# A reordered state space scan, and norm sums collected in the stages ahead of the norms

## What was changed

In the scan, the widening of the input matrices and that of the output matrices get semaphores of their own. ScalarE widens the inputs and makes angles and tables for tile c+2 before it takes tile c's output. TensorE's work for a tile is split in four (`inputs`, `lags`, `within`, `states`), and `within` of the next tile comes after `inputs` and `lags` of the one behind it. VectorE does `angles` right after it has read the inputs instead of at the end of the tile.

For the norms, the stage ahead collects sums. `output_and_gate` adds the eight tiles into `tmp[3]` on VectorE, and the layer norm multiplies this one tile with the ones. `mixer_output` squares each tile on ScalarE and adds the squares on VectorE in the same way. `combine` of layer 0 squares on ScalarE and sums on TensorE into bank 7. The first norm of the second block still makes its sums itself.

```diff
--- before.py
+++ after.py
@@ -419,6 +419,11 @@
...
                 dve.sem_inc(summed, 1)
+                if m == 1:
+                    step(dve.tensor_tensor(k.tmp[:, 3, :], k.X[:, 0, :], k.X[:, 1, :], ALU.add), wait=False)
+                elif m > 1:
+                    dve.wait_ge(dve_step, step.n - 2)
+                    step(dve.tensor_tensor(k.tmp[:, 3, :], k.tmp[:, 3, :], k.X[:, m, :], ALU.add), wait=False)
             dve.sem_inc(k.weights_used, 3)
@@ -431,9 +436,7 @@
...
         def _(pe):
-            for c in range(DC):
-                last = pe.matmul(k.ps[:, 0, :], k.ones[:, :], k.X[:, c, :], start=(c == 0), stop=(c == DC - 1))
-            last.then_inc(sums, 1)
+            pe.matmul(k.ps[:, 0, :], k.ones[:, :], k.tmp[:, 3, :], start=True, stop=True).then_inc(sums, 1)
             for c in range(DC):
...
@@ -702,7 +705,7 @@
...
-        with k.stage(15) as (block, wide_ready, frac_ready, rounded, angle_ready, table_ready, rho_ready, z_ready, z_read,
+        with k.stage(16) as (block, in_wide, out_wide, frac_ready, rounded, angle_ready, table_ready, rho_ready, z_ready, z_read,
                              lag_ready, lag_copied, products_ready, y_ready, y_read, dve_step, act_step):
...
@@ -718,18 +721,23 @@
...
             def _(act):
-                def widen(c):
+                def widen_in(c):
                     if c >= 2:
                         act.wait_ge(z_ready, c - 1)
+                    for h in range(2):
+                        ins = act.activation(E_wide[:, c % 2, :, h, :], E[:, :, :, 64 * c:64 * c + 64].rearrange("p n a t -> p (n a) t"),
+                                             ACT.Copy, scale=col(k, "ssm_row_half", h))
+                    ins.then_inc(in_wide, 1)
+
+                def widen_out(c):
+                    if c >= 2:
                         act.wait_ge(y_ready, c - 1)
                     for h in range(2):
-                        act.activation(E_wide[:, c % 2, :, h, :], E[:, :, :, 64 * c:64 * c + 64].rearrange("p n a t -> p (n a) t"),
-                                       ACT.Copy, scale=col(k, "ssm_row_half", h))
                         for part in range(2):
...
                                                  ACT.Copy, scale=col(k, "ssm_state_half", h))
-                    ins.then_inc(wide_ready, 1)
+                    ins.then_inc(out_wide, 1)
...
@@ -755,18 +763,22 @@
...
-                widen(0)
+                widen_in(0)
+                widen_out(0)
                 turns(0)
                 tables(0)
-                widen(1)
+                widen_in(1)
                 turns(1)
                 tables(1)
+                widen_out(1)
                 for c in range(DC):
+                    if c + 2 < DC:
+                        widen_in(c + 2)
+                        turns(c + 2)
+                        tables(c + 2)
                     take(c)
                     if c + 2 < DC:
-                        widen(c + 2)
-                        turns(c + 2)
-                        tables(c + 2)
+                        widen_out(c + 2)
                 act.preload_act_table_set(GELU)
...
@@ -779,7 +791,7 @@
...
-                    pe.wait_ge(wide_ready, c + 1)
+                    pe.wait_ge(in_wide, c + 1)
                     if c:
...
@@ -789,6 +801,9 @@
...
                     ins.then_inc(z_ready, 1)
+
+                def lags(c):
+                    pe.wait_ge(out_wide, c + 1)
                     if c >= 2:
...
@@ -797,30 +812,40 @@
...
-                def outputs(c):
-                    y = lambda b, r: k.ps[32 * b:32 * b + 32, 4 + c % 2, NB * r:NB * r + NB]
+                y = lambda c, b, r: k.ps[32 * b:32 * b + 32, 4 + c % 2, NB * r:NB * r + NB]
+
+                def within(c):
                     pe.wait_ge(lag_copied, c + 1)
...
                             for b in range(4):
-                                pe.matmul(y(b, r), lag[32 * b:32 * b + 32, c % 2, r - s_, :], u(c, b, s_),
+                                pe.matmul(y(c, b, r), lag[32 * b:32 * b + 32, c % 2, r - s_, :], u(c, b, s_),
                                           start=(r == 0), stop=False)
+
+                def states(c):
                     pe.wait_ge(products_ready, c + 1)
...
                             for b in range(4):
-                                ins = pe.matmul(y(b, r)[:, 1:NB], O_wide[:, c % 2, part, r + 1, b, :],
+                                ins = pe.matmul(y(c, b, r)[:, 1:NB], O_wide[:, c % 2, part, r + 1, b, :],
                                                 by_tile(prod[2 * part])[:, b, 0:NB - 1], start=False,
...
                 inputs(0)
+                lags(0)
+                inputs(1)
+                within(0)
+                lags(1)
                 for c in range(DC):
+                    states(c)
+                    if c + 2 < DC:
+                        inputs(c + 2)
+                        lags(c + 2)
                     if c + 1 < DC:
-                        inputs(c + 1)
-                    outputs(c)
+                        within(c + 1)
...
@@ -853,6 +878,8 @@
...
                     dve.sem_inc(z_read, 1)
+                    if 1 <= c < DC - 1:
+                        angles(c + 1)
                     step(dve.tensor_tensor(rot[0], rot[0], other[0], ALU.add), wait=False)
...
@@ -867,8 +894,6 @@
...
                     dve.sem_inc(products_ready, 1)
-                    if c + 2 < DC:
-                        angles(c + 2)
                     if c + 1 < DC:
...
@@ -1631,6 +1656,9 @@
...
+    folded = i == 2
+    sums = k.ps[:, 7, :] if l and i == 1 else k.ps[:, 0, :]
+    from_x = not l and i == 1
     with k.stage(5) as (block, squared, summed, deviation, scaled, shifted):
...
@@ -1638,18 +1666,23 @@
...
         def _(pe):
-            for c in range(DC):
-                pe.wait_ge(squared, c + 1)
-                last = pe.matmul(k.ps[:, 0, :], k.ones[:, :], k.B[:, c, :], start=(c == 0), stop=(c == DC - 1))
-            last.then_inc(summed, 1)
+            if folded:
+                pe.matmul(sums, k.ones[:, :], k.tmp[:, 3, :], start=True, stop=True).then_inc(summed, 1)
+            if from_x:
+                for c in range(DC):
+                    pe.wait_ge(squared, c + 1)
+                    last = pe.matmul(sums, k.ones[:, :], k.B[:, c, :], start=(c == 0), stop=(c == DC - 1))
+                last.then_inc(summed, 1)
...
             act.preload_act_table_set(LOG_EXP)
-            for c in range(DC):
-                act.activation(k.B[:, c, :], k.X[:, c, :], ACT.Square).then_inc(squared, 1)
-            act.wait_ge(summed, 1)
-            act.activation(k.tmp[:, 0, :], k.ps[:, 0, :], ACT.Ln, bias=col(k, "eps", 0), scale=1.0 / D)\
+            if from_x:
+                for c in range(DC):
+                    act.activation(k.B[:, c, :], k.X[:, c, :], ACT.Square).then_inc(squared, 1)
+            if from_x or folded:
+                act.wait_ge(summed, 1)
+            act.activation(k.tmp[:, 0, :], sums, ACT.Ln, bias=col(k, "eps", 0), scale=1.0 / D)\
                 .then_inc(deviation, 1)
...
@@ -2327,7 +2360,8 @@
...
     n0 = k.first[f"out_2{l}"]
-    with k.stage(2) as (block, product_ready, dve_step):
+    square, total = k.tmp[:, 0:2, :], k.tmp[:, 3, :]
+    with k.stage(4) as (block, product_ready, mixed, squared, dve_step):
         @block.sync
...
@@ -2338,17 +2372,38 @@
...
                 if m >= 4:
-                    pe.wait_ge(dve_step, m - 3)
+                    pe.wait_ge(mixed, m - 3)
                 accumulate(k, pe, k.ps[:, m % 4, :], n0 + m // 4, m % 4 * P, k.C, DC).then_inc(product_ready, 1)
+
+        @block.scalar
+        def _(act):
+            for m in range(DC):
+                act.wait_ge(mixed, m + 1)
+                if m >= 2:
+                    act.wait_ge(dve_step, m - 1)
+                act.activation(square[:, m % 2, :] if m else total, k.X[:, m, :], ACT.Square).then_inc(squared, 1)
...
             step = Steps(dve, dve_step)
+
+            def fold(m):
+                dve.wait_ge(squared, m + 1)
+                if m:
+                    step(dve.tensor_tensor(total, total, square[:, m % 2, :], ALU.add))
+                else:
+                    dve.sem_inc(dve_step, 1)
+                    step.n += 1
+
             for m in range(DC):
                 dve.wait_ge(product_ready, m + 1)
-                step(dve.scalar_tensor_tensor(k.X[:, m, :], k.ps[:, m % 4, :], mod(k, l, "g1", m), k.X[:, m, :], ALU.mult, ALU.add))
+                dve.scalar_tensor_tensor(k.X[:, m, :], k.ps[:, m % 4, :], mod(k, l, "g1", m), k.X[:, m, :], ALU.mult, ALU.add)\
+                    .then_inc(mixed, 1)
                 if m % 4 == 3:
                     dve.sem_inc(k.weights_used, 1)
+                if m:
+                    fold(m - 1)
+            fold(DC - 1)
@@ -2712,7 +2767,7 @@
...
     fetched = k.rows_fetched
-    with k.stage(3) as (block, mixed, turned, dve_step):
```

(23 more changed lines are left out.)

## The program it belongs to

```python
def layer_norm(h, g, b, eps=LN_EPS):
    h32 = h.astype(jnp.float32)
    mu = h32.mean(-1, keepdims=True)
    var = jnp.square(h32 - mu).mean(-1, keepdims=True)
    return ((h32 - mu) * lax.rsqrt(var + eps) * g.astype(jnp.float32) + b.astype(jnp.float32)).astype(h.dtype)
...
def s5_mixer(x, w_in, ...):
    u, z = jnp.split(x @ w_in, 2, axis=-1)
...
    bu = jnp.einsum("blgh,gph->blgp", ug, b_bar)
    a_seq = jnp.broadcast_to(a_bar, bu.shape)
    states = lax.associative_scan(_ssm_combine, (a_seq, bu), axis=1)[1]
    y = jnp.einsum("blgp,ghp->blgh", states, c_mat).real + d_skip.astype(f32).reshape(SSM_GROUPS, SSM_GROUP) * ug
    y = jax.nn.gelu(y.reshape(bsz, seqlen, D_INNER).astype(x.dtype))
...
# first block, four layers
        r = DN_ALPHA * x + y
        r = r + (p[i] @ ple_proj[i]) * jax.nn.sigmoid(r @ ple_gate[i])
        x = layer_norm(r, ln_g[i], ln_b[i])
...
# second block, two layers
        h = rms_norm(x, norm1_g[l]) * (1 + sc1) + sh1
        x = x + g1 * token_mixer(h, ...)
        h = rms_norm(x, norm2_g[l]) * (1 + sc2) + sh2
        x = x + g2 * hierarchical_moe(h, ...)
```

## Baseline

| | before |
|---|---|
| measured, median of 3 | 4284.96 us (4282.95 to 4286.96) |
| profiled execution, its own time | 4278.93 us |
| span of that execution's trace | 4277.1 us |
| TensorE matmul busy (PE) | 3563.9 us, 83% |
| TensorE weight load busy (PEld, overlaps PE) | 1883.2 us, 44% |
| VectorE busy (DVE) | 1369.3 us, 32% |
| ScalarE busy (ACT) | 725.9 us, 17% |
| GpSimd busy (POOL) | 83.0 us, 2% |
| mean granted TensorE clock | 0.903 of full |
| HBM traffic | 162 GB/s over the span |

### Its profile

The page is one execution under the profiler, slowest core; times in us unless marked ns, Lnnn a source line. Parts: engine busy times, 40 slices in busy tenths (PEclk is TensorE's granted clock), DMA queues, the critical chain, the costliest instruction groups (busy, mean ns, idle before and its releaser), DMA issues. The chain is left out here.

```text
span 4277.1 us, 49489 instructions
## 1 busy us (share of the span) xinstructions
PE 3563.9 (83%) x20384; PEld 1883.2 (44%) x20384; DVE 1369.3 (32%) x2292; ACT 725.9 (17%) x1285; POOL 83.0 (2%) x68
## 2 busy tenths in 40 slices
PE   8998659979968888999788387999968757699996
PEld 3433434434457743444334335454533334455453
DVE  1112650131156611862245812010114484311011
ACT  0002331010133311000340211111114121211110
POOL 0000000000011100000000000000000000000000
PEclk9999879989989989999889588999988967799998
DMA  4221102121130022672102114999970210299996
GB/s 154 79 93 48 40 30 79 64 90 68 54 118 32 33 96 97 235 291 98 61 1 79 40 51 196 428 429 429 429 317 31 79 40 20 103 417 430 428 429 279
DMA packets 130036, 696.67 MB, mean 163 GB/s; under 512 B 13072, under 2 KB 18704, under 8 KB 99664
## 3 DMA queue, kind: packets, MB, share of 16 engines
q1 hardware_dynamic: 110176, 650.13, 37.8%
q10 hardware_dynamic: 17392, 35.85, 2.2%
q0 software_dynamic: 2304, 8.39, 0.6%
HBM read 652.91 MB, written 41.42 MB: 162 GB/s over the span
## 5 line engine op out<-in xcount | busy, mean ns | idle before, releaser
L190 PE MATMUL banks<-work_a,weight_ring 128*128 128x512 f32 x1280 | 567.7, 605 | 61.2 <-PEq L140 37.4
L190 PE MATMUL banks<-residual,weight_ring 128*128 128x512 f32 x1280 | 561.4, 600 | 44.0 <-PEq L140 44.0
L2603 PE MATMUL banks<-weight_ring,work_c 128*64 128x512 f32 x2240 | 493.6, 593 | 26.0 <-DMA weight_ring<-in_w 24.3
L190 PEld LDWEIGHTS banks<-work_a,weight_ring 128*128 128x128 f32 x1280 | 248.0, 195 | 380.3 <-issue 356.7
L190 PEld LDWEIGHTS banks<-residual,weight_ring 128*128 128x128 f32 x1280 | 245.5, 193 | 355.2 <-issue 355.0
L190 PE MATMUL banks<-work_b,weight_ring 128*128 128x512 f32 x768 | 334.3, 592 | 4.9 <-DVE work_b L412 2.9
L2603 PEld LDWEIGHTS banks<-weight_ring,work_c 128*64 128x64 f32 x2240 | 176.6, 137 | 335.1 <-issue 286.8
L2592 PE MATMUL banks<-tmp,work_b 128*128 128x128 f32 x2368 | 277.5, 279 | 34.4 <-DVEq L2685 34.4
L2592 PEld LDWEIGHTS banks<-tmp,work_b 128*128 128x128 f32 x2368 | 270.4, 194 | 63.1 <-DVEq L2685 34.7
L2618 PE MATMUL banks<-weight_ring,tmp 128*64 128x512 f32 x1120 | 248.0, 594 | 29.0 <-ACT tmp L2650 29.0
L2693 DVE TENSOR_TENSOR tmp<-tmp,banks 128x512 f32<-128x512 f32 x35 | 37.9, 1083 | 726.0 <-PE banks L2603 726.0
(11 more groups left out here) (538 smaller groups left out, 3708.9 us busy)
## 6 DMA issues: line engine op xcount, KB each, us to landing
weight_ring<-in_w SPq DMA_DIRECT2D x210, 2048.0 KB, 17.6
weight_ring<-in_conv_w_in SPq DMA_DIRECT2D x16, 2048.0 KB, 12.8
work_b<-in_w_ada_chunks SPq DMA_DIRECT2D x12, 2048.0 KB, 7.5
work_c<-in_w_ada_chunks SPq DMA_DIRECT2D x12, 2048.0 KB, 7.6
expert_rows<-work_c ACTq DMA_DIRECT2D x35, 512.0 KB, 10.2
weight_ring<-in_ple_gate SPq DMA_DIRECT2D x8, 2048.0 KB, 10.0
weight_ring<-in_rwkv_w_rkvz SPq DMA_DIRECT2D x8, 2048.0 KB, 8.7
rwkv_scratch<-tmp ACTq DMA_DIRECT2D x48, 256.0 KB, 2.0
```

The source lines that it names most:

```text
L190: last = pe.matmul(bank, w[:, c, m:m + size], src[:, c, :], start=(c == 0), stop=(c == kc - 1))
L2603: ins = pe.matmul(k.ps[side[h], 2 + j, :], xb[:, c, side[h]], slots[j][h][:, c, :], start=(c == 0), stop=(c == DC - 1))
```

## Forecast, written ahead of the run

The prediction saw no engine full in the scan: a ring of waits set the tile, and each engine's own work would once it was cut. 59 + 17 + 24 = 100 us off 4285 gave 4185 us, range 4166 to 4212.

## Timing with the edit

The kernel now needs 2.5% less time.

| | before | after |
|---|---|---|
| measured, median of 4 | 4284.38 us (4282.95 to 4286.96) | 4174.95 us (4173.80 to 4177.56) |
| ratio | | 0.9745, 95% interval 0.9728 to 0.9762 |
| span of the profiled execution | 4277.1 us | 4175.5 us |
| TensorE matmul busy | 3563.9 us | 3527.8 us |
| VectorE busy | 1369.3 us | 1399.2 us |

The change takes 109.4 us off the median and 101.6 us off the traced span; the traced execution of before (4278.93 us) lies 5.5 us under its median, that of after (4177.56 us) 2.6 us above. VectorE has 29.9 us more to do and the kernel is faster all the same: what went away is waiting.

A forecast was written before the change was run, and what follows sets the result against it.

The forecast's parts named there:

- 59 us in the state space scan: Scan: six of the seven gaps between tiles lose the long wait, 6 x 9.9 = 59 us, at 12 us per tile.
- 17 us in the layer norms: Layer norms: two matmuls of the sums stay of 16; net 4.2 us saved, four times, 17 us.
- 24 us in the modulated norms: Modulated norms: 7.3 us saved twice behind mixer_output and 9.5 us in combine, together 24 us.
- a ring: Scan: ScalarE takes output, widens, makes angles; VectorE makes products; only then TensorE begins next inputs; 21.94 us per tile.
- VectorE's own work of 11.8 us: Scan: work left per tile on VectorE without its 10.1 us wait, about 11.8 us; expected step 12 us.
- The feared way to end slower: TensorE's stricter scan order keeps tiles as long, norms' freed time returns as low clock and weight waits: about 4295 us; slower 0.01.
- the forecast's three parts: Layer norms: remaining sum matmuls about 1.1 us, VectorE's last addition 0.65 us ahead, squares after longer idle time 1.2 us.
- 1.2 were allowed: Layer norms: TensorE reaches the squares after longer idle time, perhaps at the lower clock; 1.2 us allowed as an estimate.
- 4 times 0.65: Layer norms: VectorE's last addition adds 0.65 us to the stage ahead, in each of four.
- 2 us of that stretch: Modulated norms: of the 10.85 us from table load to logarithm pass, about 2 us remain.
- 1.5 us for the tail: Behind mixer_output: a last square and addition cost 1.5 us more, leaving 7.3 us saved, twice.
- The squares in combine are hidden as forecast: Combine: the queue's weight issues last until 3202.5 us, beyond the arithmetic, and should hide the added squares; 9.5 us fall away.

## Looking back

### Why the prediction was right, and which of its terms were mis-sized

The forecast was 4185 us (4166 to 4212) from three terms: 59 us in the state space scan, 17 us in the layer norms, 24 us in the modulated norms. The kernel took 4174.95 us, against 4284.38 us before. "Before" and "after" are the kernels without and with the change. Before was measured anew beside the runs that took the change apart, at 4278.8 us beside those told here with four executions.

**Main cause.** Before, ScalarE took a tile's output and widened two matrices before it made the angles of a later tile. VectorE stood idle for those angles 71.3 us in 8 waits, and TensorE for VectorE 71.4 us in 7. One tile of before, from the end of ScalarE's turns on (the take of an output at 512.30 us and the widening lie ahead of them); L744 prepares the angles, L831 makes them, L839 is the update of the lags and L788 the next inputs on TensorE:

```profile
517.46 0.72 ACT L744 ACTIVATE tmp<-tmp,column_params 128x512 f32<-128x512 f32 x1
518.21 0.69 DVE L831 SCALAR_TENSOR_TENSOR tmp<-tmp 128x512 f32<-128x512 f32 x1 [9.61 <-ACT tmp L744]
...
519.45 0.25 DVE L839 SCALAR_TENSOR_TENSOR ssm_lag<-ssm_kept,column_params,ssm_lag 128x32 f32<-128x32 f32 x1
...
522.61 4.01 PE L788 MATMUL banks<-work_b,ssm_b_wide 32*128 32x128 f32 x64 [10.37 <-DVEq L855]
```

ScalarE's new order alone, with TensorE's order, VectorE and the norms as before, took the kernel from 4278.8 to 4232.0 us and the step from tile to tile from 21.9 to 14.0 us. VectorE doing the angles earlier brings the step to 12.4 us (with the angles alone put back to the end of the tile it was 14.0 us); with the whole new scan and the old norms the kernel took 4223.3 us, so the scan gives 55.6 us. The other 47 us come with the new norms.

**The scan, 59 us forecast, 56.2 us in the traces.** The reading was: a ring, each engine idle for half a tile, and once it is cut VectorE's own work of 11.8 us sets the step. Right in mechanism. Two things were off:
- The step is 12.44 us and not 12. In five of the eight tiles GpSimd's 1.04 us operation now falls on VectorE's update of the lags, which takes 0.68 us there and took 0.25 us before, when VectorE was idle while GpSimd worked. With GpSimd started later the update took 0.25 us again, and an addition 1.30 instead of 0.69 us, and the step was 12.62 us. On VectorE 11.8 us of work in isolation are not 11.8 us beside another engine.
- The prediction counted the change in TensorE's order among the things that cut the ring. With ScalarE's new order in place it does nothing: with TensorE's order put back the kernel took 4176.05 us and the step stayed at 12.43 us. The 10.4 us of TensorE's wait in a tile were the other side of the same ring, and fell to at most 2.9 us with ScalarE's order alone.

The feared way to end slower, that TensorE queues behind ScalarE's late widening, showed as 7.4 us in 6 waits, off the path; and the two expert stages kept their length (563.3 to 562.6 us, 531.7 to 532.5 us).

**The layer norms, 17 us forecast.** The stages shortened by 17.7 us and those ahead grew by 1.5, so 16.1. That it came out so near is luck in part: the forecast's three parts were each off, and offset one another. The new sum takes 2.04 us and not 1.1, the squares of the first layer norm 8.75 us and not 7.13, since TensorE's granted clock is 0.50 (the lower of its two levels, 1.2 GHz) for the sum and 0.81 on the mean of the squares. Windows over the sum and the squares of the first layer norm, before and after (us, busy by engine, granted clock, DMA share, GB/s):

```profile
379.70:386.90 7.20, 7.11 (x16) 2.96 (x16) 0.00 (x0) 1.28 (x1) 0.00 (x0) 1.00 0.00 0
388.30:395.50 7.20, 7.13 (x16) 2.95 (x16) 3.51 (x6) 4.17 (x7) 0.00 (x0) 1.00 0.00 0
```

```profile
380.70:382.80 2.10, 2.04 (x2) 0.50 (x2) 0.00 (x0) 1.28 (x1) 0.00 (x0) 0.50 0.00 0
384.20:393.00 8.80, 8.75 (x16) 3.60 (x16) 3.50 (x6) 4.17 (x7) 0.00 (x0) 0.81 0.00 0
```

In all four layer norms of before, the squares behind the sixteen matmuls of the sum took 7.13 us; behind the two of after they took 8.75 to 9.44 us. In the first, that costs 0.9 + 1.6 us where 1.2 were allowed. In return the other three had a slow start in before already: there the sum took 8.69 to 8.99 us, so more was to be had (25.8 to 20.8 us in the second stage, against 24.1 to 20.6 us in the first). And the stages ahead grew by 1.5 us together, not by 4 times 0.65: in three of the four the queue was still issuing weights when the last addition ended (in the one ahead of the second layer norm the addition ended at 823.21 us, the issue at 827.09 us).

**The modulated norms, 24 us forecast, 30 us in the traces.** This term was the one mis-sized most; the mechanism held. The three stages went from 19.9, 20.2 and 18.8 us to 9.3 us each, 31.1 us together, and the stages ahead grew by 1.1. Three things were off:
- The forecast took the stretch from the load of ScalarE's function table to the logarithm from one norm, 10.85 us, for all three. It was 11.96, 12.20 and 10.85 us, as the sixteen matmuls took 9.94, 10.19 and 8.83 us, at a granted clock of 0.70, 0.68 and 0.82. That is 2.5 us:

```profile
2543.16 9.94 PE L1643 MATMUL banks<-work_b,const_ones 128*128 128x512 f32 x16 [3.66 <-ACT work_b L1650]
```

```profile
3204.86 10.19 PE L1643 MATMUL banks<-work_b,const_ones 128*128 128x512 f32 x16 [9.77 <-ACT work_b L1650]
```

- It left 2 us of that stretch where a product stays, and 1.30 are: the one product (1.10 us) is hidden under the table load (1.28 us). That is 1.4 us for two norms.
- It charged 1.5 us for the tail of each `mixer_output`; these stages changed by -0.3 and +1.2 us. In before the queue ended them behind VectorE, in after VectorE ends them, so a part of the tail was there already. The rest of the -0.3 was not traced.

The squares in combine are hidden as forecast (+0.3 us): TensorE ends its sums at 3119.0 us, the queue its issues at 3119.4 us.

**What stays open.** 59 + 17 + 24 = 100 us were forecast. Between the two traces lie 101.6 us, between the medians of before and after 109.4 us, and between before measured anew (4278.8 us) and the kernel with TensorE's order put back 102.8 us. The executions of before range from 4275.4 to 4287.0 us. A part of this scatter can be named: stages whose code is the same take different times. The gated recurrence of layer 0 took 112.7 us in before and 108.6 us in after. The last stretch of it, before and then after:

```profile
2460.00:2481.00 21.00, 16.18 (x70) 10.09 (x68) 8.00 (x20) 5.07 (x9) 0.00 (x0) 0.66 0.00 1
```

```profile
2391.00:2409.00 18.00, 13.10 (x73) 8.40 (x72) 8.00 (x20) 5.19 (x10) 0.00 (x0) 0.88 0.00 0
```

TensorE's granted clock is higher there in after (0.88 against 0.66 on the mean). Why was not tried. All three kernels with the old norms took 112.7 to 113.9 us in this stage, and four of the five with the new ones 108.6 us; the fifth, with GpSimd later, took 113.0 us, so the new norms alone do not settle it. The short convolution of layer 3, also unchanged, went the other way, from 240.5 to 243.9 us. The 7.8 us by which the medians differ more than the traces were not traced.

### What to carry to other kernels

Where two engines both show long waits of the same size, look for one ring, walk it once, and find the engine whose queue holds a ready task behind a task that waits: moving the next tile's angles and tables ahead of the take of the output in ScalarE's list gave 46.8 us, and a rewrite of TensorE's order on top of it nothing. Price a removed stretch of matmuls with what it did for the clock of the next stretch, measure each copy of a repeated stage rather than one, and ask of every tail added to a stage which engine ended it before. Moving sums into a stage that another queue ended anyway cost 0.3 us here.

### What the runs showed of the hardware that was not expected

GpSimd and VectorE held each other up whichever came first. A 128x32 update on VectorE took 0.25 us alone and 0.68 us when it started 0.4 us into a GpSimd operation of 1.04 us; a GpSimd operation that started 0.05 us into a 0.69 us operation of VectorE took 1.54 us, and an addition of VectorE that started inside it 1.30 instead of 0.69 us. VectorE's copy out of a PSUM bank, which ran inside the GpSimd operation of 1.04 us, kept its 0.29 us. The Trainium skill, page "SBUF — State Buffer", section "Who interferes with whom", says that a VectorE instruction with two SBUF inputs contends with a GpSimd instruction that reads SBUF. The same section of the Trainium skill says that a VectorE instruction with at most one SBUF input, outside the two-port modes, does not contend. The Trainium skill, same page, section "SBUF: two separate sides", says that whichever of the two starts first gets the shared port pair for its whole instruction and the other blocks. The sightings agree: the update and the addition have two SBUF inputs, the copy has none, and the update ended at 521.88 us, 0.04 us after GpSimd's 521.84.

TensorE's granted clock fell inside tiles of some 18 us. With ScalarE's old order put back, seven of the eight groups of 64 matmuls that add up a tile's states began behind 2.5 to 3.0 us of idle time and took 3.00 to 3.61 us (one of them 3.37 us, granted 0.55 on the mean). In the kernel after the change seven of the eight followed other matmuls without a gap and took 1.92 to 2.01 us (granted 1.00 where it was read); the eighth, behind 2.0 us of idle time, took 3.19 us.
